# The stage in front of an RWKV recurrence: order of the products, buffers per direction, decays beside dense products

### What is the reference?

```python
def rwkv7_mixer(h, mu, w_r, w_k, w_v, w0, w1, w2, a0, a1, a2, g1, g2, k_k, k_a, r_k, ...):
    hp = jnp.pad(h, ((0, 0), (1, 1), (0, 0)))
    xx = 0.5 * (hp[:, :-2] + hp[:, 2:]) - h
    xr, xw, xk, xv, xa, xg = (h + xx * mu[i] for i in range(6))
    r, k, v = xr @ w_r, xk @ w_k, xv @ w_v
    g = jax.nn.sigmoid(xg @ g1) @ g2
    kk = heads(k * k_k)
    kk = kk / jnp.maximum(jnp.sqrt(jnp.sum(kk * kk, axis=-1, keepdims=True)), 1e-12)

    def direction(dirn):
        wl = w0[dirn] + jnp.tanh(xw @ w1[dirn]) @ w2[dirn]
        decay = jnp.exp(-jnp.exp(-jax.nn.softplus(-wl) - 0.5))
        a = jax.nn.sigmoid(a0[dirn] + (xa @ a1[dirn]) @ a2[dirn])
        kd = k * (1.0 + (a - 1.0) * k_a)
        y = wkv7_scan(r, decay, kd, v, -kk, kk * a, reverse=(dirn == 1))
        return y, jnp.sum(r * kd * r_k, axis=-1, keepdims=True) * v
    ...
```

### Which lines change?

The stage is rebuilt. The first half of the key weights and the first-level low ranks are multiplied first, each mix has a buffer of its own, and the keys' mix is made in two halves. The second-level decay and gain products of both directions follow, the two directions next to each other on different rows of the array; then come r, the key norms, v, and one bonus reduction for both directions together (the factor r_k has moved into its selecting matrix). Scans, exponentials and key factors have separate buffers for each direction; key factors and the first keys-times-gains move to ScalarE, the gain product that GpSimd did moves to VectorE. The decay before a token is read from the exponentials shifted by one token instead of being exponentiated by itself. The zero fills of the recurrence's buffers lie on GpSimd, at new points. The diff, cut to its core:

```diff
 TensorE
-            pe.wait_ge(x_mixed, 1)
-            square_features("rw_r", x_mix[0])
-            pe.wait_ge(x_mixed, 2)
-            square_features("rw_k", x_mix[1])
-            pe.wait_ge(x_mixed, 3)
-            square_tokens("rw_v", x_mix[0])
+            wc = chunk("rw_k_a")
...
+            for half in range(2):
+                pe.wait_ge(x_mixed, half + 1)
+                for i in range(2):
+                    for j in range(2):
+                        for kb in range(4 * half, 4 * half + 4):
+                            ins = mm(b_(G["rw_k_a"] + i)[:, j * T:(j + 1) * T], lhsT=wc[:, kb * 512 + 256 * i + j * P:][:, :P],
+                                     rhs=x_k[:, kb, :], start=j == 0 and kb == 0, stop=j == 1 and kb == KB - 1,
+                                     skip_group_check=True)
...
+            for i, src in enumerate((x_w, x_a)):
...
+            low_rank("wl", 0, 0, "lora_w")
...
+            wc = chunk("rw_k_b")
+            for i in range(2):
+                features(G["rw_k_b"] + i, wc, (256 * i, 256 * i + P), x_k)
+            low_rank("al", D, T, "lora_a")
             n = G["kk_ss"]
...
+            for i in (0, 1):
+                receptance(i)
             pe.wait_ge(kk_rnorm, 1)
             pe.wait_ge(in_back, 16)
             for q in range(4):
...
-            for d in range(2):
-                for name in ("wl", "al"):
-                    for q in range(4):
-                        low_rank(name, d, q)
-                n = G[f"bonus{d}"]
...
-            pe.wait_ge(abkr_ready, 2)
-            pe.wait_ge(b_scaled, 2)
+            for i in (2, 3):
+                receptance(i)
+            pe.wait_ge(x_mixed, 7)
+            square_tokens("rw_v", x_v)
+            n = G["bonus"]
+            free(n)
+            pe.wait_ge(rks_ready, 1)
...
 ScalarE
+            def decays_of(d):
+
+                act.wait_ge(cum_done, d + 1)
+                A(r_AR[d][:, :, 1, :], r_cum[d].rearrange("p (k t) -> p k t", t=P), ACT.Exp, scale=-0.5 * DECAY).then_inc(e_down, 1)
+                A(r_ex[:, 24 * d:24 * d + 24], r_ex[:, 24 * d:24 * d + 24], ACT.Exp, scale=-0.5 * DECAY).then_inc(e_state, 1)
+                A(r_cum[d], r_cum[d], ACT.Exp, scale=0.5 * DECAY, bias=col("ln_half")).then_inc(e_up, 1)
+
+            def key_factor(d):
+
+                for fb in range(KB):
+                    ins = A(r_kh3[d][:, fb, :], r_bh3[d][:, fb, :], ACT.Identity, scale=ka_h[:, fb:fb + 1], bias=ka_1[:, fb:fb + 1])
+                ins.then_inc(kf_ready, 1)
...
 VectorE
+            for half in range(2):
+                difference(half)
+                mix(2, x_k, range(4 * half, 4 * half + 4))
+            mix(1, x_w, range(KB))
+            mix(4, x_a, range(KB))
+            mix(5, x_g, range(KB))
+            mix(0, x_r, range(KB))
+            mix(3, x_v, range(KB))
...
+            step(decayed_keys(0))
+            scaled_gains(0)
+            dve.wait_ge(e_up, 1)
             settle()
+            step(tt_(r_bh[0], r_bh[0], r_cum[0], ALU.mult))
+            for i in range(4):
+                dve.wait_ge(*when_read(rw_group("rw_r", i)))
...
+            tt_(r_AR[0][:, :, 1, :], r_AR[0][:, :, 1, :], tiled_(r_rT), ALU.mult).then_inc(keys_ready, 1)
             for d in range(2):
-                rw_prepare(d)
+                dve.wait_ge(kf_ready, d + 1)
+                step(tt_(r_kh[d], r_kh[d], r_kT, ALU.mult))
+            settle()
+            step(tt_(rks, r_kh[0], r_kh[1], ALU.add))
+            settle()
+            tt_(r_kh[0], r_kh[0], r_cum[0], ALU.mult).then_inc(keys_ready, 1)
+            tt_(rks, rks, r_rT, ALU.mult).then_inc(rks_ready, 1)
...
+            for part in range(5):
+                second_direction(part)
...
 GpSimd
-            for d in range(2):
-                pool.wait_ge(rks_ready, d + 1)
-                pool.wait_ge(e_up, d + 1)
-                m(r_bh[d], r_bh[d], e_up_buf, ALU.mult).then_inc(b_scaled, 1)
-            pool.wait_ge(abkr_ready, 2)
+            pool.wait_ge(psum_full, G["rw_v"] + 3 + 1)
...
-            for ap in LA[1] + LB[1]:
+            for ap in LA[1]:
                 g.memset(ap, 0.0).then_inc(kept_zero, 1)
+            pool.wait_ge(keys_ready, 2)
+            pool.wait_ge(rks_ready, 1)
+            g.memset(xflat, 0.0).then_inc(kept_zero, 1)
+            pool.wait_ge(last_keys_ready, 2)
+            g.memset(hflat, 0.0).then_inc(kept_zero, 1)
+            pool.wait_ge(psum_full, G["bonus"] + 1)
+            for d in range(2):
+                for h in HALVES:
+                    g.memset(S[d][h], 0.0).then_inc(state_zero, 1)
```

More of the change, by code:

```diff
@@ L124, in _groups @@
     out += [("sw_ov3", 1, 6)]
-    out += [("swa_o_a", 3, 0, 1, 7), ("tx_ffn1_a", 2), ("swa_o_b", 1), ("tx_ffn1_b", 2), ("up1", 22), *then_norm("down1", 2, "rw"), ("rw_r", 4), ("rw_k", 4), ("rw_v", 4), ("kk_ss", 1), ("lora1", 2), ("kk_bc", 4)]
-    for d in range(2):
-        out += [(f"wl{d}", 4), (f"al{d}", 4), (f"bonus{d}", 1)]
+    out += [("swa_o_a", 3, 0, 1, 7), ("tx_ffn1_a", 2), ("swa_o_b", 1), ("tx_ffn1_b", 2), ("up1", 22), *then_norm("down1", 2, "rw"),
+            ("rw_k_a", 2), ("lora_w", 1), ("lora_a", 1), ("wl", 8), ("lora_g", 1), ("rw_k_b", 2), ("al", 8), ("kk_ss", 1),
+            ("rw_r_a", 2), ("kk_bc", 4), ("rw_r_b", 2), ("rw_v", 4), ("bonus", 1, 7)]
     out += key_products(0, 0, 0) + key_products(0, 0, 2)
@@ L180, in chunk_last_group @@
     put("w_in", [x + 1, x + 3, x + 5, G["dt"], G["z"] + 1, G["z"] + 3])
-    for name in ("xa_k", "xa_v", "xa_q", "rw_r", "rw_k", "rw_v"):
+    for name in ("xa_k", "xa_v", "xa_q", "rw_v"):
         put(name, [G[name] + 1, G[name] + 3])
+    put("rw_r", [rw_group("rw_r", 1), rw_group("rw_r", 3)])
+    for name in ("rw_k_a", "rw_k_b"):
+        put(name, [G[name] + 1])
     for name, n in (("w_out", 2), ("xa_o", 2), ("swa_o", 2), ("rw_o", 2), ("qkv", 3)):
@@ L353, in lay_out @@
             columns(i["rwkv_k_k_2"][0]), columns(i["rwkv_k_a_2"][0]), columns(i["rwkv_r_k_2"][0]),
-            plain_gain(i["swa_q_gain_2"][0]), plain_gain(i["swa_k_gain_2"][0])]
+            plain_gain(i["swa_q_gain_2"][0]), plain_gain(i["swa_k_gain_2"][0]),
+            np.full((P, 1), -math.log(2), np.float32)]
     prm = np.concatenate(cols, axis=1)
@@ L424, in build @@
         S_last = sb("S_last", 512)
+        bonus_sel = sb("bonus_sel", KB * 16)[:, :]
         prm = sb("prm", N_COLS)
@@ L544, in build @@
         x_mixed = sem("x_mixed")
+        diff_ready = sem("diff_ready")
+        kf_ready = sem("kf_ready")
+        e_up = sem("e_up")
+        bonus_made = sem("bonus_made")
+        rks_ready = sem("rks_ready")
+        keys_ready = sem("keys_ready")
+        second_keys = sem("second_keys")
+        last_keys_ready = sem("last_keys_ready")
+        state_zero = sem("state_zero")
         kk_rnorm = sem("kk_rnorm")
-        rks_ready = sem("rks_ready")
-        abkr_ready = sem("abkr_ready")
-        b_scaled = sem("b_scaled")
         gate_sigmoid = sem("gate_sigmoid")
@@ L637, in build @@
         r_bh3, r_kh3 = [three(ap) for ap in r_bh], [three(ap) for ap in r_kh]
[L639 to L644, removed]
+        x_k, x_w, x_a, x_g, x_r, x_v = [three(slot[i]) for i in (4, 6, 5, 7, 12, 13)]
+        x_diff = three(slot[8])
+        r_rT, r_kT, r_kk, rks = hflat, slot[11], slot[10], slot[11]
+        r_kT3, r_kk3, rks3 = map(three, (r_kT, r_kk, rks))
+        r_th, r_cum = [slot[9], slot[0]], [xflat, slot[1]]
+        rn_out, rn_in = [S_last[0:16, T * i:T * i + T] for i in range(2)]
+        rn_t = r_low[0:16, 0:T]
+        masks_in = slot[11][:, 0:2 * MSK_DIR]
         back = slot[14][0:16, 1024:2048]
+        r_AR = [arena[:, 4096 + 4096 * d:8192 + 4096 * d].rearrange("p (k a t) -> p k a t", a=2, t=P) for d in range(2)]
         S = [[slot[14][:, 1024:1536], slot[14][:, 1536:2048]], [r_low, S_last[:, :]]]
@@ L678, in build @@
         qss, qrs, qrt = tiny(40), tiny(40), tiny(20)
-        r_fac, r_fin = tiny(16), tiny(16)
-        r_mid = tiny(16)
+        r_ex = tiny(48)
+        r_fac = [r_ex[:, 24 * d + 16:24 * d + 24] for d in range(2)]
+        r_mid = [mx[:, 16 * d:16 * d + 16] for d in range(2)]
         r_bon = tiny(32)
@@ L964, in _, with keys_out @@
                 squares_of_x(7, tt, "down1")
-            act.dma_start(back, io["back"]).then_inc(in_back, 16)
-            act.dma_start(masks_in, io["masks"]).then_inc(in_masks, 16)
-            for i in range(4):
[L969 to L977, removed]
+            def keys_out(i):
+                n = rw_group("rw_k", i)
+                act.wait_ge(psum_full, n + 1)
+                A(r_kT3[:, 2 * i:2 * i + 2, :], b3(n, 2, T), ACT.Copy)
+                for j in range(2):
+                    fb = 2 * i + j
+                    A(r_AR[0][:, 2 * fb:2 * fb + 2, 0, :], b_(n)[:, j * T:(j + 1) * T].rearrange("p (i t) -> p i t", i=TT),
+                      ACT.Square, scale=col("k_k", fb))
+                for j in range(2):
+                    fb = 2 * i + j
```

(216 more changed lines are left out.)

202 lines of the change are left out of this document (43 added, 159 removed).

### What did one profiled run look like?

The page is one execution under the profiler, slowest core; times in us unless marked ns, Lnnn a source line. Parts: engine busy times, 40 slices in busy tenths (PEclk is TensorE's granted clock), DMA queues, the critical chain, the costliest instruction groups (busy, mean ns, idle before and its releaser), DMA issues.

```text
span 1607.5 us, 24015 instructions
## 1 busy us (share of the span) xinstructions
PE 1461.1 (91%) x10732; PEld 1063.6 (66%) x10732; DVE 578.8 (36%) x1060; ACT 294.3 (18%) x605; POOL 126.8 (8%) x178
## 2 busy tenths in 40 slices
PE   7999689899999995999999789954888898999999
PEld 6875358488884444488874376543777764888843
DVE  4555531122220128233330221489544435233310
ACT  2211111211110115111110001132333331111100
POOL 5535000000000000000000000113000000000000
PEclk9999689999999998999999889955999999999999
DMA  8443004053444441144444524000000021444442
GB/s 307 158 150 141 24 12 179 25 194 144 151 155 157 167 151 48 55 155 157 157 157 149 188 94 145 25 0 1 4 4 30 30 107 53 166 151 155 157 157 79
DMA packets 16614, 182.37 MB, mean 113 GB/s; under 512 B 1648, under 2 KB 3824, under 8 KB 5888
## 3 DMA queue, kind: packets, MB, share of 16 engines
q1 hardware_dynamic: 14320, 175.12, 29.8%
q10 hardware_dynamic: 2192, 5.72, 1.0%
HBM read 179.78 MB, written 1.05 MB: 112 GB/s over the span
## 4 chain that ended last, share of the span: by engine, by line
PE 81%; DVE 10%; issue 3%; POOL 3%; ACT 3%; DMA 0%; DVEq 0%; ACTq 0%; POOLq 0%
PE banks L1135 33%; PE banks L1368 14%; PE banks L1166 12%; PE banks L1145 4%; PE banks L1573 3%; PE banks L1562 2%; PE banks L1319 2%; ACT weight_ring L1028 1%; PE banks L1121 1%; DVE weight_ring L2332 1%; PE banks L1456 1%; PE banks L1530 1%; PE banks L1687 1%; PE banks L1638 1%; PE banks L1293 1%
## 5 line engine op out<-in xcount | busy, mean ns | idle before, releaser
L1135 PE MATMUL banks<-hT,weight_ring 128*128 128x256 f32 x2240 | 488.5, 380 | 1.0 <-DVE hT L1833 1.0
L1135 PEld LDWEIGHTS banks<-hT,weight_ring 128*128 128x128 f32 x2240 | 425.5, 190 | 62.6 <-issue 1.4
L1368 PE MATMUL banks<-weight_ring,arena 128*128 128x512 f32 x528 | 227.4, 592 | 0.0
L2108 DVE SCALAR_TENSOR_TENSOR arena<-banks,prm,arena 128x255 f32<-128x255 f32 x220 | 96.1, 478 | 306.0 <-ACT arena L893 197.7
L1368 PEld LDWEIGHTS banks<-weight_ring,arena 128*128 128x128 f32 x528 | 100.1, 190 | 124.1 <-issue 123.9
L1166 PE MATMUL banks<-weight_ring,arena 128*128 128x512 f32 x288 | 128.2, 604 | 3.1 <-ACT arena L1053 1.2
L1842 DVE TENSOR_TENSOR x<-x,banks 128x512 f32<-128x512 f32 x28 | 19.2, 686 | 279.5 <-PE banks L1368 194.1
L1166 PEld LDWEIGHTS banks<-weight_ring,arena 128*128 128x128 f32 x288 | 55.2, 194 | 70.7 <-issue 69.7
L1135 PE MATMUL banks<-arena,weight_ring 128*128 128x256 f32 x384 | 85.5, 386 | 10.4 <-DVE arena L2227 10.2
L1135 PEld LDWEIGHTS banks<-arena,weight_ring 128*128 128x128 f32 x384 | 74.3, 194 | 21.6 <-DVE arena L2227 10.6
L893 ACT ACTIVATE arena<-banks,prm 128x256 f32<-128x256 f32 x66 | 33.7, 560 | 241.9 <-PE banks L1135 207.7
(11 more groups left out here) (374 smaller groups left out, 1477.2 us busy)
## 6 DMA issues: line engine op xcount, KB each, us to landing
weight_ring<-in_wall SPq DMA_DIRECT2D x81, 2048.0 KB, 8.0
weight_ring<-in_wall SPq DMA_DIRECT2D x2, 1024.0 KB, 7.5
x<-in_x_tok ACTq DMA_DIRECT2D x2, 512.0 KB, 4.2
arena<-in_mem_tok SPq DMA_DIRECT2D x1, 1024.0 KB, 18.3
arena<-in_wall SPq DMA_DIRECT2D x1, 1024.0 KB, 5.0
arena<-in_wide SPq DMA_DIRECT2D x2, 512.0 KB, 4.2
out_y<-x ACTq DMA_DIRECT2D x4, 256.0 KB, 2.0
arena<-in_masks ACTq DMA_DIRECT2D x1, 896.0 KB, 11.4
```

The source lines that it names most:

```text
L1135: ins = mm(b_(n)[:, j * T:(j + 1) * T], lhsT=wc[:, kb * 512 + c0:][:, :P], rhs=xT[:, kb, :], start=kb == 0, stop=kb == blocks - 1)
L1368: ins = mm(b_(tile_group(name, tt, c)), lhsT=actT[:, fb, tt * P:(tt + 1) * P], rhs=wc[:, (fb % 4) * D + c * 512:][:, :512], start=fb == 0, ...
L2108: ins = stt(out, src, col(f"fcw{i}", tap * nb_ + fb), out, ALU.mult, ALU.add)
```

### How long did it take before?

| | |
|---|---|
| time, median of 3 runs | 1604.85 us (1603.22 to 1607.58) |
| the profiled execution's own time | 1609.36 us |
| its span | 1607.5 us |
| busy TensorE, weight loads apart | 1461.1 us (91%) |
| busy VectorE | 578.8 us (36%) |
| busy ScalarE | 294.3 us (18%) |
| busy GpSimd | 126.8 us (8%) |
| share of the last-ending chain: PE, DVE, ACT, POOL | 81%, 10%, 3%, 3% |
| mean granted TensorE clock | 0.945 |

### What did the forecast say?

TensorE alone should bound the stage before the recurrence: start near 924 us, about 112 us of products, 14 second-level and 7 bonus, first key product near 1057, 63 us earlier. Forecast 1542 us, between 1530 and 1558.

### Did it help?

Run time went down by 4.3%.

| | before | after |
|---|---|---|
| time, median | 1605.2 us (4 runs, 1603.22 to 1607.58) | 1536.24 us (4 runs, 1533.18 to 1537.59) |
| span of the profiled execution | 1607.5 us | 1535.7 us |
| busy PE, DVE, ACT, POOL | 1461.1, 578.8, 294.3, 126.8 us | 1428.4, 550.4, 300.2, 115.4 us |
| share of the last-ending chain: PE, DVE | 81%, 10% | 86%, 7% |
| mean granted TensorE clock | 0.945 | 0.973 |

The ratio of times is 0.9567, with a 95% interval of 0.9548 to 0.9587: 69 us less.

A forecast was written before the change was run, and what follows sets the result against it.

The forecast's parts named there:

- After the low ranks TensorE is mostly waiting, at the lower clock.: Kernel before, 1040.75 to 1119.74 us: VectorE sets the pace, busy 32.28 of 36 us; TensorE 18.70, granted clock 0.52.
- TensorE alone bounds the stage after the change.: Last normalisation to first key products: VectorE's scans, exponentials and factors run while TensorE does r and v.
- TensorE starts near 924 us.: Start of the stage: mixing the keys in halves lets TensorE start about 4 us earlier.
- About 112 us of dense and small products stay.: TensorE's products for r, k, v and low ranks, up to 1040.75 us before, keep about 112 us.
- The second-level low-rank products cost 14 us and the bonus 7 us.: TensorE before the key products: 64 matmul records at 0.225 us, about 14 us; one bonus reduction, about 7 us.
- the three terms: In the sum to the first key product: second-level products about 14 us, bonus about 7 us, start near 924 us.
- the forecast 1057 us: First key product of the recurrence: forecast near 1057 us, 63 us earlier than 1119.74.
- VectorE keeps some 28 us of work beside v and the bonus and ends about level with TensorE.: After receptances and key norms: about twelve full-width products of 2.29 us, against about 35 us of values and bonus.
- the feared way to about 1610 us: Before the key products: VectorE's tail waits behind fills, TensorE stays at lower clock, adding some 65 us; chance of slower 0.01.
- GpSimd's fills may hold VectorE up.: VectorE's tail: a product beside GpSimd took 6.60 us instead of 2.29; VectorE may end level or some microseconds behind.
- The recurrence stays as it is.: Behind the stage, from the key products on: the recurrence was forecast unchanged.
- the forecast range: Whole kernel's time: between 1530 and 1558 us, around 1542 us.

### Why was the prediction right, and where its sum was off?

The main cause: in front of the recurrence TensorE no longer waits for VectorE. TensorE was idle for 52.5 of the stage's 201.0 us before and for 6.1 of 128.9 us after, and the products that it does beside the decays run mostly at the higher clock (0.92 granted over the stage instead of 0.76). With the dense products put first again and all else kept, the kernel took 1568.5 us, so 32 of the 69 us are dense products hiding VectorE's chain. From the other side, with nothing but v moved into the gaps of the kernel before, it took 1577.95 us, 28 us less than the kernel before in the same round, about the 27.47 us that v takes on TensorE. With nothing but the gate's product moved behind the decays it took 1593.59 us, 12.4 us less. If the 32 and the 12.4 us are added as if they were independent, about 25 us are left. No run takes these apart. In the traces, TensorE starts 4.7 us sooner after the transposed input (5.5 instead of 10.2 us), and VectorE does 26 us less work in the stage; 8.6 of the 26 us are two full-width products that took 6.60 us each beside GpSimd's product before and take 2.29 us each now that VectorE does that product too. How much of the work counts by itself was not isolated.

- *After the low ranks TensorE is mostly waiting, at the lower clock.* Half right: from 1041 us to the key products at 1119.74 us it was busy for 39.8 of 78.7 us, at a granted clock of 0.51. So the gain is not the wait alone: what it did there, the second-level low-rank products and two bonus reductions, takes 12.1 us after the change, which covers the 25.7 us by which TensorE's busy time in the stage fell.
- *TensorE alone bounds the stage after the change.* Right. From 923.26 us the chain runs through TensorE up to the key products, with 2.5 us elsewhere.
- *TensorE starts near 924 us.* Right: 923.26 us.
- *About 112 us of dense and small products stay.* Right in size, but two errors cancel. Of the 123.35 us from 923.26 to 1046.61, 7.73 are second-level low-rank products and 4.32 the bonus, which leaves 111.3 us. The 112 us, though, held 3.3 us in which TensorE waited for the gate's mix (1024.79 to 1028.13 us in the kernel before), and that wait is gone. The products alone took 108.4 us before and 110.7 us after. Most of their growth is a stretch at the lower clock: behind the key norms' products the second half of r took 16.92 us at a granted clock of 0.83, its first half 14.01 us.
- *The second-level low-rank products cost 14 us and the bonus 7 us.* These two terms were mis-sized: 7.73 and 4.32 us. For the first, the prediction took 0.225 us for one record, the price of a product over 128 rows. A record of one direction alone, over 64 rows, does cost that: with half of v moved between one direction's decay and gain products in the kernel before, 16 of them took 3.72 us at a granted clock of 1.00, 0.233 us each. But the change puts the two directions' products next to each other on different rows, and there 32 took 3.73 us at the same clock, 0.117 us each. The Trainium skill, TensorEngine Tiling (Array Packing), "Theoretical Speedup", gives up to twice the rate where the small dimension is at most 64; the trace agrees, with 0.233 against 0.117 us. No run of the changed kernel keeps the two directions apart, so this rests on the comparison of two traces. The bonus's 7 us are what one such reduction took in the kernel before at a granted clock of 0.50 (6.98 us); after the change it ran at 0.78 on average. With the start, the three terms are 9.7 us of the 10.4 us by which the first key product came earlier than the forecast 1057 us.
- *VectorE keeps some 28 us of work beside v and the bonus and ends about level with TensorE.* Right: it took 28.3 us, from 1015.69 to 1043.98 us, and ended 2.6 us before the bonus. TensorE's clock was 1.00 through v, so the feared way to about 1610 us, with VectorE's tail stalled and TensorE at the lower clock, did not come.
- *GpSimd's fills may hold VectorE up.* This step failed: the prediction used the 6.60 us that a VectorE product took beside a GpSimd product as the price beside a fill. A full-width product that ran wholly inside fills took 2.29 us, as it does alone. What the fills do lengthen is VectorE's scalings by one operand: eight of them took 7.95 us beside four fills and 2.67 us without, and in the changed kernel the gate's two took 1.42 and 1.96 us beside a fill, 0.28 and 0.27 us in a run that had them apart from the fills. The Trainium skill, SBUF — State Buffer, "Who interferes with whom", has both: a VectorE instruction with two SBUF inputs contends with a GpSimd instruction that reads SBUF, not with one that only writes, and the two-port modes, which a scaling can enter, contend with GpSimd. The trace agrees, with these numbers.
- *The recurrence stays as it is.* Right within 1.2 us, counted from the first reading of its key products.

The time of 1536.24 us lies in the forecast range, 6 us below the forecast 1542 us, although the key products started 10.4 us sooner than forecast. Of the difference, 1.3 us went behind their start. Most of the rest lies between executions: the profiled one of the kernel before, in whose trace the forecast counts, took 1609.36 us, 4.2 us above the median of 1605.2 us, and the profiled one after the change 1537.59 us, 1.4 us above its median.

### What carries over to other kernels?

Before moving work, look for the stretch in which the bounding engine sits at its lower clock with another engine busy nearly all the time, and list the products that do not depend on that engine: each that fits into the gap can leave the chain by its full length, as v did here with 28 us for 27.47 us of products. Then ask what a moved product is now in front of: with the gain products behind half of v, and fills beside scalings, the same idea gave 13 us. Products that nobody soon reads, like the gate's, belong behind those that start a long chain on another engine.

### What did the runs show of the hardware?

TensorE's clock fell without an idle gap. In the changed kernel it was granted 1.00 up to 1044 us, 0.68 in the next two microseconds and 0.50 from 1046 to 1050, while the engine was busy without a break: with products of 16 moving columns (the bonus), then with the first key products. The same sequence, in the run in which the two directions' low-rank products take turns by blocks of two, kept 1.00 throughout. What decides was not settled. The clock also fell earlier in the stage of the changed kernel: behind the key norms' products, which use 16 rows, it was 0.73 from 996 to 998 us and 0.50 from 998 to 1002, with TensorE again busy without a break, and back at 1.00 from 1004 us on. The run with the blocks of two shows this second fall too (0.67, then 0.50).

The windows of the bonus and the first key products in the changed kernel (length, busy PE, PEld, DVE, ACT, POOL, clock, DMA share, GB/s):

```profile
1042.00:1044.00 2.00, 2.00 (x19) 1.86 (x17) 1.99 (x1) 0.60 (x1) 1.64 (x1) 1.00 0.01 4
1044.00:1046.00 2.00, 2.00 (x14) 2.00 (x15) 0.00 (x0) 0.00 (x0) 2.00 (x3) 0.68 0.00 0
1046.00:1048.00 2.00, 2.00 (x11) 1.70 (x13) 0.00 (x0) 0.00 (x0) 2.00 (x2) 0.50 0.00 0
```

PE is busy for the whole of each window while the clock goes from 1.00 to 0.50.
